# First norm per token, alternating convolution taps and earlier sample states in a hybrid decoder trunk

### What is the reference?

```python
D_MODEL, SEQ, DEC_BATCH, D_FF = 1024, 512, 8, 2816
CONV_CH, CONV_W, M_GROUPS, M_HEADS, M_HEAD_DIM, M_D_STATE = 512, 31, 4, 32, 64, 128

def rmsnorm(x, w):
    y = xf * lax.rsqrt(jnp.mean(xf * xf, axis=-1, keepdims=True) + EPS)
    return (y * w.astype(F32)).astype(x.dtype)

for layer in range(DEPTH):                      # xp: prompt, xs: samples
    x = x + 0.5 * swiglu_ffn(x, *f1)
    h = rmsnorm(x, mix_norm[layer])
    x = x + (conv_attn_mixer(h, ...) if layer % 2 == 0 else mamba2_mixer(h, ...))
    x = x + 0.5 * swiglu_ffn(x, *f2)

def conv_attn_mixer(...):
    u = glu_a * jax.nn.sigmoid(glu_g)
    c, conv_new = causal_dwconv(u, conv_prev, conv_w, conv_b)      # 31 taps, 512 channels
    ...

def mamba2_mixer(...):
    ...
    y, h_last = ssd_scan(x, dt, a, bmat, cmat, h0, chunk)          # samples: one step from ssm_prev
    y = y + d_skip * x
    y = y * jax.nn.silu(z)
    yg = yg * lax.rsqrt(jnp.mean(yg * yg, axis=-1, keepdims=True) + EPS)   # by group
    out = (yg * norm_w) @ w_out
```

### What does the change do?

There are three parts. In the setup ScalarE squares the input token by token as it lands, VectorE adds each up into one column of `ms0`, and small products with the identity spread these sums over the partitions; `hh` and `hl` are made straight from the transposed banks, and `xT` is kept behind them. In the first step of every feed-forward block the norm's root and reciprocal come between the mixing and the splitting of the token sums. In the attention stage the convolution takes a tap of one block and a tap of another in turn, and a tap waits only for the last one of its own block. In the Mamba stage the sample rows of a group come behind the mean of the group before (in the first group, behind the first projection) and ahead of its out projection; up to 7 of the 8 `sample_y` sums of a group come ahead of its heads, and the queue of loads is put in another order.

```diff
-                norm_zero(pool, 0)
-                for k in range(KB):
-                    pool.wait_ge(norm_acc, 1 + k)
-                    pool.wait_ge(norm_sq, 1 + k)
-                    pool.tensor_tensor(ssum[:, :], ssum[:, :], sqs[:, k, :], ALU.add).then_inc(norm_acc, 1)
+                pool.sem_inc(norm_acc, KB + 1)
+                pool.sem_inc(norm_sq, KB)
...
+                def square_sum(t, n, b, m):
+
+                    dve.wait_ge(turn_act, n)
+                    dve.tensor_reduce(ms0[0:m, t:t + 1], xsq[0:m, b, :], AX.X, ALU.add).then_inc(turn_dve, 1)
+
+                square_sum(NTT, 1, 2, B)
+                for t in range(NTT - 1):
+                    square_sum(t, t + 2, t % 2, P)
+                dve.wait_ge(turn_tr, KB)
+                dve.tensor_copy(cwv[:, :], PS[:, 7, P:P + CW * CB])
+                dve.tensor_copy(mwv[:, :], PS[:, 7, 2 * P:2 * P + MCW * MCD // P]).then_inc(turn_dve, 1)
                 for k in range(KB):
-                    if k % 2 == 0:
-                        dve.wait_ge(turn_tr, k + 2)
-                        dve.tensor_copy(xT[:, k, 0:T], PS[:, k, :]).then_inc(turn_dve, 1)
-                    if k >= 1:
-                        norm_split_lo(dve, 0, V_NORM[FFN_W[0]], k - 1)
-                norm_split_lo(dve, 0, V_NORM[FFN_W[0]], KB - 1)
+                    dve.wait_ge(norm_hi, k + 1)
+                    dve.scalar_tensor_tensor(out=hl[:, k, 0:T], in0=PS[:, k, :], scalar=vec[:, c0 + k:c0 + k + 1],
+                                             in1=hh[:, k, 0:T].bitcast(F32), op0=ALU.mult, op1=ALU.subtract)\
+                        .then_inc(norm_lo, 1)
+                    if k == 1:
+                        square_sum(NTT - 1, NTT + 1, (NTT - 1) % 2, P)
...
+                act.activation(xsq[0:B, 2, :], xin[0:B, NTT, :], ACT.Square).then_inc(turn_act, 1)
+                for t in range(NTT):
+                    act.wait_ge(x_in[t], 16)
+                    if t >= 2:
+                        act.wait_ge(turn_dve, t + 1)
+                    act.activation(xsq[:, t % 2, :], xin[:, t, :], ACT.Square).then_inc(turn_act, 1)
+                act.wait_ge(turn_dve, 1)
+
+                def hi_part(k):
+
+                    act.wait_ge(turn_tr, k + 2 if k < KB - 2 else k + 3)
+                    c0 = V_NORM[FFN_W[0]] + k
+                    act.activation(hh[:, k, 0:T], PS[:, k, :], ACT.Copy, scale=vec[:, c0:c0 + 1]).then_inc(norm_hi, 1)
+
+                def keep(k):
+
+                    act.wait_ge(norm_lo, k + 1)
+                    act.activation(xT[:, k, 0:T], PS[:, k, :], ACT.Copy).then_inc(turn_act, 1)
+
+                for k in range(2):
+                    hi_part(k)
+                for k in range(2):
+                    keep(k)
+                for k in range(2, KB):
+                    hi_part(k)
+                for k in range(2, KB):
+                    keep(k)
+                act.wait_ge(turn_act, NTT + 1 + KB)
...
                             if s0 == 0 and isinstance(t, int) and t == 0:
-                                token_sums(u)
-                            if is_first(s0, t, u):
-                                norm_root(act, ni, mean_bank)
+                                token_mix(u)
+                                if u == 0:
+                                    first_root() if f == 0 else norm_root(act, ni, mean_bank)
+                                token_split(u)
...
+                            if first and f == 0 and kind == "f":
+                                pe.wait_ge(turn_act, NTT + 1 + (2 if u == 0 else 6))
+                                pe.wait_ge(norm_lo, 2 if u == 0 else KB)
...
+                                    if first and u == 1 and q == 1 and f == 0:
+                                        pe.wait_ge(norm_sd, 1)
...
+                        def first_mean():
+
+                            pe.wait_ge(turn_act, NTT + 1 + KB)
+                            pe.wait_ge(turn_dve, NTT + 3)
+                            for t in range(NTT):
+                                pe.matmul(PS[:, 7, t * P:(t + 1) * P], ms0[:, t:t + 1].to_broadcast([P, P]),
+                                          ident[:, :], start=t == 0, stop=t == NTT - 1)
+                            pe.matmul(PS[:, 6, 0:B], ms0[0:B, NTT:NTT + 1].to_broadcast([B, P]), ident[0:B, 0:B],
+                                      start=True, stop=True).then_inc(norm_ms, 1)
...
+                            ins = dve.tensor_scalar(out, uA[:, c, w:w + T], col, vec[:, V_CB + c:V_CB + c + 1],
+                                                    ALU.mult, ALU.add)
                         else:
-                            ch(dve.scalar_tensor_tensor(out=out, in0=uA[:, c, w:w + T], scalar=col, in1=out,
-                                                        op0=ALU.mult, op1=ALU.add))
+                            dve.wait_ge(S["d_chain"], last_tap[c])
+                            ins = dve.scalar_tensor_tensor(out=out, in0=uA[:, c, w:w + T], scalar=col, in1=out,
+                                                           op0=ALU.mult, op1=ALU.add)
+                        ins.then_inc(S["d_chain"], 1)
+                        ch.n += 1
+                        last_tap[c] = ch.n
...
-                            c, w = divmod(pos[0], CW)
-                            conv_step(c, w)
+                            pair, i = divmod(pos[0], 2 * CW)
+                            conv_step(2 * pair + i % 2, i // 2)
...
+                        k = g * B
+                        if g >= 1:
+                            ahead(o_slot(g - 1, 1))
+                            for _ in range(3):
+                                next_state(k)
+                                k += 1
+                        for unit in units[1:]:
+                            ahead(slot_of(unit))
...
+                        def sample_rows():
+
+                            pe.wait_ge(S["silu_done"], NX * (g + 1))
+                            if g >= 1:
+                                pe.wait_ge(S["dec_exp"], g * HPG)
+                            else:
+                                pe.wait_ge(S["tot"], 2)
+                            for j in range(2):
+                                ins = pe.transpose(PS[0:B, 4, j * MN:(j + 1) * MN], xc[:, GB + j, T:NT], ident[:, :])
+                            pe.wait_ge(S["smp_exp"], 1)
+                            for j in range(GB):
+                                ins = expand(PS[:, 4, 2 * MN + j * 2 * B:2 * MN + (j + 1) * 2 * B], g * HPG + 2 * j,
+                                             smp[:, :])
+                            ins.then_inc(S["exs_mm"], 1)
...
                             group_mean(g - 1)
+                        sample_rows()
                         between(1)
...
-                        for j in range(2):
-                            ins = pe.transpose(PS[0:B, 6, j * MN:(j + 1) * MN], xc[:, GB + j, T:NT], ident[:, :])
-                        pe.wait_ge(S["smp_exp"], 1)
-                        for j in range(GB):
-                            ins = expand(PS[:, 6, 2 * MN + j * 2 * B:2 * MN + (j + 1) * 2 * B], g * HPG + 2 * j,
-                                         smp[:, :])
-                        ins.then_inc(S["exs_mm"], 1)
-                        pe.wait_ge(S["exs_cp"], g + 1)
                         exp_bc(g, 0)
...
+                        act.wait_ge(S["exs_mm"], g + 1)
+                        if g >= 1:
+                            act.wait_ge(S["bs_st"], 16 * g)
+                            act.wait_ge(S["ms_new"], g * B)
+                        act.activation(exs[:, :, :], PS[:, 4, 2 * MN:2 * MN + GB * 2 * B]
+                                       .rearrange("p (j c) -> p j c", j=GB), ACT.Copy)
+                        act.activation(bsr[:, :], PS[0:B, 4, 0:2 * MN], ACT.Copy).then_inc(S["exs_cp"], 1)
...
+                        dve.wait_ge(S["exs_cp"], g + 1)
+                        dve.tensor_tensor(xdt[:, :, :], xc[:, 0:GB, T:NT], exs[:, :, 0:B], ALU.mult)\
+                            .then_inc(S["xdt_done"], 1)
                         between(1)
                         if g >= 1:
-                            for q in range(2):
-                                add_out(g - 1, q)
+                            add_out(g - 1, 0, {2: lambda: sample_y(0), 3: lambda: sample_y(1)})
+                            add_out(g - 1, 1, {0: lambda: sample_y(2), 2: lambda: sample_y(3),
+                                               3: lambda: sample_y(4)})
...
+                        if g >= 1:
+                            sample_y(5)
                         between(3)
                         state(2)
                         state(3)
+                        early = 1
+                        if g >= 1:
+                            early = 7
+                        sample_y(early - 1)
...
-                            if hd >= 1:
-                                sample_y(hd - 1)
```

(80 more changed lines are left out.)

79 lines of the change are left out of this document (37 added, 42 removed).

### What did one profiled run look like?

One profiled execution on the slowest core, in us unless ns is written; L12 is line 12 of the kernel. 1 busy time (PEld: TensorE's weight loads), 2 busy tenths in 40 slices (PEclk: granted clock), 3 DMA queues, 4 the chain that ended last, 5 costly groups with the idle time before them and its releaser, 6 DMA issues.

```text
span 2456.0 us, 45867 instructions
## 1 busy us (share of the span) xinstructions
PE 2301.5 (94%) x18817; PEld 2201.0 (90%) x18817; DVE 1640.6 (67%) x1921; ACT 849.0 (35%) x1041; POOL 426.9 (17%) x323
## 2 busy tenths in 40 slices
PE   5999999987779999999999999989899978999998
PEld 5999999984569999999999999979898858999998
DVE  5666565678856766566757576787777757756563
ACT  5333233224424333234323233443434324323223
POOL 2000003580002000003000003061616174000002
PEclk8999999998989999999999999999999988999999
DMA  3242425582612242423242424243433232242422
GB/s 110 70 116 77 112 77 163 161 233 77 202 52 69 68 121 77 112 77 112 62 125 72 114 77 124 70 121 91 118 93 113 81 96 71 67 123 77 112 77 78
DMA packets 412887, 248.56 MB, mean 101 GB/s; under 512 B 12658, under 2 KB 387802, under 8 KB 412688
## 3 DMA queue, kind: packets, MB, share of 16 engines
q1 hardware_dynamic: 412279, 246.28, 35.2%
q10 hardware_dynamic: 460, 0.20, 0.0%
HBM read 232.48 MB, written 14.61 MB: 101 GB/s over the span
## 4 chain that ended last, share of the span: by engine, by line
PE 71%; DVE 16%; ACT 5%; POOL 3%; issue 3%; DMA 2%; SPq 0%; ACTq 0%; DVEq 0%; POOLq 0%
PE PS L239 47%; PE PS L744 15%; DVE wl L216 2%; POOL prod L1135 2%; PE PS L1347 2%; ACT wh L212 2%; DVE cbuf L1499 1%; DVE xcs L2322 1%; PE PS L1310 1%; DVE rstd L303 1%; PE PS L1226 1%; PE PS L2098 1%; PE PS L1293 1%; DVE hl L285 1%; DMA raw<-in_ffn_up_dram 1%
## 5 line engine op out<-in xcount | busy, mean ns | idle before, releaser
L239 PE MATMUL PS<-hh,wh 128*128 128x260 f32 (+1 forms) x2512 | 518.9, 288 | 34.7 <-DVE hl L285 12.9
L239 PE MATMUL PS<-hh,wl 128*128 128x260 f32 (+1 forms) x2512 | 510.2, 285 | 0.0
L239 PE MATMUL PS<-hl,wh 128*128 128x260 f32 (+1 forms) x2512 | 509.6, 285 | 0.0
L239 PEld LDWEIGHTS PS<-hh,wh 128*128 128x128 f32 (+1 forms) x2512 | 392.3, 191 | 49.4 <-issue 37.3
L216 DVE TENSOR_TENSOR wl<-raw,wh 128x2048 fp32r<-128x2048 f32 (+2 forms) x187 | 342.0, 1829 | 138.1 <-ACT wh L212 136.6
L239 PEld LDWEIGHTS PS<-hl,wh 128*128 128x128 f32 (+1 forms) x2512 | 391.2, 190 | 0.2
L239 PEld LDWEIGHTS PS<-hh,wl 128*128 128x128 f32 (+1 forms) x2512 | 391.1, 190 | 0.2
L212 ACT ACTIVATE wh<-raw 128x2048 fp32r<-128x2048 f32 (+2 forms) x187 | 266.5, 1425 | 301.1 <-PE PS L239 271.2
L276 POOL TENSOR_TENSOR sqr<-xT 128x520 f32 (+1 forms) x47 | 51.6, 1098 | 1610.6 <-DVE xT L915 1391.9
L239 PE MATMUL PS<-hid_h,wh 128*128 128x260 f32 x1408 | 285.4, 284 | 2.1 <-DVE hid_l L909 2.1
L239 PE MATMUL PS<-hid_h,wl 128*128 128x260 f32 x1408 | 283.9, 283 | 0.0
(11 more groups left out here) (357 smaller groups left out, 4549.1 us busy)
## 6 DMA issues: line engine op xcount, KB each, us to landing
raw<-in_ffn_gate_dram SPq DMA_DIRECT2D x88, 512.0 KB, 4.0
raw<-in_ffn_up_dram SPq DMA_DIRECT2D x88, 512.0 KB, 5.2
raw<-in_ffn_down_dram SPq DMA_DIRECT2D x128, 256.0 KB, 3.0
raw<-in_m_in_proj_dram SPq DMA_DIRECT2D x40, 512.0 KB, 5.3
raw<-in_ffn_down_dram SPq DMA_DIRECT2D x64, 192.0 KB, 2.6
page<-in_cache_sb_v_dram SPq DMA_DIRECT2D x48, 256.0 KB, 3.0
raw<-in_ab_in_proj_dram SPq DMA_DIRECT2D x20, 512.0 KB, 5.1
ms_b<-in_state_ssm_dram SPq DMA_DIRECT2D x32, 256.0 KB, 3.3
```

The costliest lines, as they stand in the source:

```text
L239: ins = pe.matmul(out, x[:, k0, c:c + m], y[:, k, half * H2:(half + 1) * H2], start=k == 0 and a == 0, stop=k == nk - 1 and a == 2)
```

### What were the times without the change?

| | before |
|---|---|
| median time | 2462.39 us |
| profiled execution | 2457.98 us, span 2456.0 us |
| mean granted clock of TensorE (share of full speed) | 0.971 |
| TensorE busy | 2301.5 us (94%) |
| VectorE busy | 1640.6 us (67%) |
| ScalarE busy | 849.0 us (35%) |
| GpSimd busy | 426.9 us (17%) |
| chain that ended last | TensorE 71%, VectorE 16%, ScalarE 5%, GpSimd 3%, issue 3%, DMA 2% |

### What was predicted before the run?

The prediction took TensorE to bound the kernel as a whole, with gains where it starves: 5 (start) + 5 (taps) + 13 + 8 + 2 (Mamba) = 33 us, giving 2430 us, range 2413 to 2447.

### Faster or slower?

Faster: a run takes 1.0% less time than it did.

The changed kernel takes 2436.64 us (median of 4 runs, 2434.80 to 2440.45) beside 2462.05 us for the kernel before: a ratio of 0.9899, with a 95% interval of 0.9883 to 0.9914. The profiled execution took 2437.74 us. That of the kernel before, 2457.98 us, lay 4 us under its median, so the two traces show 20 of the 25 us.

The account below looks back on a forecast made before the run.

Parts of the forecast that it names:

- the two terms of 5 us each: Start of the kernel and taps of the attention stage: each was predicted to save 5 us.
- The start, predicted at 5 us: Kernel start: of the 13.46 us of GpSimd's additions only 5 counted, as squares and row sums precede the feature split.
- The step that the additions on GpSimd go away: Kernel start: with sums by token, GpSimd's eight additions, 13.46 us from 30.52, are no longer needed.
- The taps, predicted at 5 us: Attention stage: taps hold about 34 us of the chain; alternating them saves 5 us in all.
- The saving on one tap: Attention taps: 0.76 us plus about 0.03 of issue when waiting for the predecessor, 0.67 otherwise; about 0.12 saved each.
- The count: Attention stage: some 44 tap steps on the chain, 1.4% of it.
- The Mamba stage, predicted at 23 us: Mamba groups: 13 us from the last group, 8 from the two middle ones, 2 from the first.
- the last group's heads would be freed: Last Mamba group: heads wait 35 us for GpSimd's samples; 22 stay for the other engines, about 13 go.
- In the middle groups: Two middle Mamba groups: sums leave VectorE's crowded head phase, an estimated 4 us gained in each.
- has the whole out projection for this: Mamba groups: begun behind the mean, GpSimd can use the out projection for its samples, some 6.3 us each.
- The first group, where 2 us of gain were predicted: First Mamba group: a gain of 2 us.
- The way to the other side: Mamba out projection: VectorE waits for five samples, net loss some 10 us in three groups, near 2475 us; slower: chance 0.03.

### Why the prediction came out near the time for other reasons

The main cause: all of the measured gain of 25.4 us comes from the start (12.8 us by the run that kept only the start) and from the alternating taps (12.6 us between that run and the one with the taps as well). The changed Mamba stage gains nothing: with the Mamba stage of before put back, the kernel took 2436.65 us beside 2436.64 us. That the prediction's 2430 us lay only 6.6 us off is luck, as two errors met: 23 us that it gave to the Mamba stage did not come, and the two terms of 5 us each were worth more than twice that by the runs. The runs of each of these kernels spread by 4 to 7 us, so the two shares are known to some us only.

**The start, predicted at 5 us.** The step that the additions on GpSimd go away held. What was left out was the order of the small loads. Before, the sample rows were the last of twelve loads on ScalarE's queue, and TensorE's first transpose waited for them until 14.88 us; the change puts them first and no longer waits for the taps there, and the transpose runs at 9.97. With the loads in the old order the long stretch of matmuls began at 80.53 us instead of 75.98, and the kernel took 2441.92 us. The rest of the 10.3 us at this point, 5.7, is what else was changed there, the norm above all, near the 5 that were predicted; it was not run by itself. The 12.8 us of the run with only the start are 2.5 more than that. Its trace does not show them (its span is 10.0 us under that of the kernel before, whose traced execution lay 4 us under its median). Root and reciprocal now come ahead of the split in the later feed-forward blocks too (from the first `hh` to the long stretch, the second block took 51.08 us instead of 52.15), but this was not measured by itself.

**The taps, predicted at 5 us.** The saving on one tap was right: 17 taps took 13.35 us one behind the other and 11.26 in turn, 0.12 us each. The count was right too: the chain of the kernel before has 46 taps in the attention heads where 44 were counted, 42 of them waiting for the tap in front, worth some 5 us; the taps off the chain gave next to nothing. The middle 57.0 us of the heads (604.16 to 661.14), with no tap on the chain but 53 of the 120 in them, became 56.4 us. What the prediction left out is the clock at which TensorE takes up the work behind the taps. In the two traces the heads became 9.2 us shorter (144.7 and 135.4 us): 3.6 in their first step, 0.6 in the middle and 5.1 in the last, which took 35.1 us before (from 661.14) and 30.0 after (from 647.49). The first products behind VectorE's work in that last step are, on the chain before and on that after:

```profile
689.99 4.53 PE PS L1293 x8
694.52 1.73 PE PS L1226 x32
```

```profile
674.16 2.37 PE PS L1371 x8
676.53 0.99 PE PS L1304 x32
```

TensorE had waited 19.1 us for VectorE before these products in the kernel before, and 16.9 us after. Their windows have the granted clock (window, busy us and instructions of TensorE, weight load, VectorE, ScalarE and GpSimd, granted clock, DMA share, GB/s), before and after:

```profile
689.90:696.30 6.40, 6.31 (x41) 3.37 (x42) 6.02 (x8) 0.04 (x1) 0.00 (x0) 0.52 0.13 41
```

```profile
674.10:677.60 3.50, 3.44 (x41) 2.04 (x42) 3.50 (x6) 0.01 (x1) 0.00 (x0) 1.00 0.67 217
```

The same 8 and 32 instructions took 6.26 us at a granted clock of 0.52, near the lower of the two levels (1.2 GHz), and 3.36 us at 1.00, the higher one (2.4 GHz). So 2.9 of the 5.1 us are the clock, and about 2 are the taps. The 12.6 us by the medians are 3.4 more than these two traces show; between the traces of the two kernels that differ in the taps alone it is 11.4 us (145.5 and 134.1 us for the heads).

**The Mamba stage, predicted at 23 us.** That the last group's heads would be freed held: from the point where the heads can begin to the last mean, 53.2 us before (1973.8 to 2027.0) became 38.5 (1968.2 to 2006.7), 14.7 us where 13 were predicted. In the middle groups the stretch from the first head's projection to the mean lost 5.6 and 5.5 us where 4 each were predicted. What failed is the step that GpSimd "has the whole out projection for this", as if it were free there. VectorE works in order, and the change puts five of its sample sums among the evacuations of the out projection and two more ahead of the heads. Each waits for GpSimd, which starts 12.8 us behind the start of the mean (1670.0 against 1657.3, with 4.58 us for the write of the rows and 3.20 for the load) and then takes some 6 us per sample. VectorE waited 7.7 us in four such places in the second group, and the tables (the stretch from a group's mean to its heads) of groups 2 and 3 took 65.3 and 65.8 us instead of 59.3 and 59.6, those of the last group 63.0 instead of 52.9. Part of this is not the change's: the kernel that keeps the new start and taps but has the Mamba stage of before, put back, has tables of 62.1, 61.7 and 50.0 us. Against that kernel the tables grew by 3.3, 4.1 and 13.0 us, the heads of the three groups gained 5.2, 6.2 and 14.6, and the three groups together gained 5.6.

The first group, where 2 us of gain were predicted, took these 5.6 us back: it lost 5.5 us against that kernel (150.49 and 144.97 us from the stage's reciprocal to the mean), 4.1 against the trace before (the same code took 148.2 to 150.8 us there in four traces). The sample rows wait there for the activations of all the group's x blocks, and they stand ahead of the second projection, which needs none of them. The chain of the changed kernel has the activation, the rows' products and the projection:

```profile
1558.31 0.64 ACT xcs L2267
...
1558.99 0.38 PE PS L2136 x2
1559.38 0.57 PE PS L2014 x16
1559.95 7.46 PE PS L240 x48
```

These 48 matmuls take 7.46 us there, at a granted clock of 0.78, and 5.74 in the group's next projection, at 1.00. With the rows behind the second projection the stretch was back at 145.13 us.

That the early sums are the price was shown twice. With the same seven sums put later the wait moved to the end of the tables, and only the last group got shorter (95.52 us instead of 101.51). With five sums instead of seven the wait was gone, the tables took 62.0 us instead of 65.6, as long as with the Mamba stage of before put back, and the kernel took 2420.02 us, 16.6 less than the change as made. In these tables it is the wait that costs and not VectorE's added work: VectorE was busy for 48.4 us of the second group's tables with five sums and with seven.

**The way to the other side**, VectorE held in the out projection by five samples, was the right mechanism. It was given too little weight: it did not turn the time, but with the first group's loss it took the whole gain of the third part. Its size was 3 to 4 us in the middle groups and 13 in the last against the kernel with the old stage put back (6 and 10 against the trace before), and the three groups still gained 5.6 us in all, where a net loss of some 10 us in each was named.

### What carries over to other kernels?

When work of a slow engine is begun earlier, look at where the consumer of its results stands in an in-order engine: each consumer put ahead of the critical work has to be due later than the producer can deliver, at its measured pace from its measured start, else the wait only moves. Add up what each landmark of a stage gains and loses: here a stage that changed throughout ended within 0.6 us, as what the heads gained was lost in the tables and in the first group. Take the same landmarks from a kernel that differs in that stage alone: with the same code the tables took 59.3 us in one trace and 62.1 in another. And the order of small loads on one queue can be worth nearly as much as the arithmetic that waits for them, here 4.6 us beside 5.7.

### What did the runs show of the hardware?

A VectorE operation that waits for the one right in front of it cost 0.785 us for 128x512 float32 elements, and 0.66 us when it waited for the one before that; an operation by itself lasted 0.75 us in both, so in turn each begins before the last has ended. The Trainium skill, in "VectorE: DVE Perf Modes", section "The DRAIN you can't avoid", says of eight copies with a semaphore after each that it "costs nothing extra here". Both orders of the taps have such a semaphore after each, so no run here shows that; what costs 0.12 us here is the wait for the operation right in front.

A VectorE operation with both inputs in SBUF (`hT` times `etot`) took 0.69 us or up to 1.51 us while GpSimd ran its sample states. The Trainium skill, in "SBUF — State Buffer", section "Who interferes with whom", says that such an operation contends with a GpSimd instruction that reads SBUF; the trace agrees, and the operation right behind it with an input in PSUM stayed at 0.69. At the start of the kernel before, the first subtraction of the token sums took 1.81 us beside GpSimd's additions, and 0.69 us in the changed kernel, where they are gone.

The 8 KB write of the rows took 1.29 us on the chain of the kernel before, in its last group, and 4.58 us in the second group of the changed one, where it stands among weight loads on the same queue. What of it is the queue was not tried.
